# A decoder trunk in f32 on one core: the gated mixer's value strips as seven block products, and block sums added by a transfer

## The diff under test

Both value strips become summed strips. In six strips of layer 1 (`gla_qk` second, both of `gla_v`, both of `gla_r`, `mix_out1` second) the sum F4 = B22 + S, no longer made by VectorE, comes by a GpSimd transfer that loads B22 from HBM again and adds it to the buffer of B12, once S is done; F2 is computed from B22 and S. The chain of the gates is placed anew among the operations of the two value strips and the first output gate strip, the scores are computed behind the first plain chunk of that strip, and some buffers are moved. (The buffers' places and the counts for loads are left out here.)

```diff
+    loaded_sums = []
+    LOADED_SUMS = ("gla_qk", "gla_v", "gla_r", "mix_out1")
     STRIPS = FF // NB
+
+    def added(g, form):
+
+        before = 4 * g - sum(1 for k in loaded_sums if k < g)
+        return before + (("S", "F2", "F6") if g in loaded_sums else ("S", "F4", "F2", "F6")).index(form) + 1
+
+    def f4_landed(g):
+
+        return 16 * (loaded_sums.index(g) + 1)
...
-            stage("gla_v", (False, False))
+            stage("gla_v", (True, True))
...
+            def sum_f4(name, i, w, col0=0):
+
+                st = strip_of(name, i)
+                col = col0 + (2 * i + 1) * NB
+                pool.wait_ge(add_done, added(st.g, "S"))
+                pool.dma_start(wide[(st.n + B12) % WIDE][:].rearrange("p (k n) -> p k n", k=4),
+                               w[NB:2 * NB, col:col + NB].rearrange("(k p) n -> p k n", p=P),
+                               accum_op=ALU.add).then_inc(f4_in, 16)
...
-                    pool.wait_ge(e_used, 3)
+                    sum_f4("gla_qk", 1, odd_w_in)
+                    sum_f4("gla_v", 0, odd_w_in, 2 * GH * GK)
+                    sum_f4("gla_v", 1, odd_w_in, 2 * GH * GK)
+                    sum_f4("gla_r", 0, odd_w_in, 2 * GH * GK + GH * GV)
+                    pool.wait_ge(sc_raw, 2 * GH)
                     pool.dma_start(gnorm_sb[:], gnorm.partition_broadcast(P)).then_inc(gnorm_in, 16)
-                    pool.wait_ge(sc_raw, 2 * GH)
-                    for t, q0 in ((0, 0), (1, P)):
-                        part = gla_sc[:, :, t, q0:T]
-                        nc.gpsimd.affine_select(out=part, in_=part, compare_op=ALU.is_ge, fill=0.0, base=0,
-                                                pattern=[[0, GH], [1, T - q0]], channel_multiplier=-1)\
+                    for part, n_q in ((slice(0, T), T), (slice(T, T + P), P)):
+                        nc.gpsimd.affine_select(out=gla_sc[:, :, part], in_=gla_sc[:, :, part],
+                                                compare_op=ALU.is_ge, fill=0.0, base=0,
+                                                pattern=[[0, GH], [1, n_q]], channel_multiplier=-1)\
                             .then_inc(sc_done, 1)
+                    sum_f4("gla_r", 1, odd_w_in, 2 * GH * GK + GH * GV)
...
+                    sum_f4("mix_out1", 1, odd_w_out)
...
-                act.wait_ge(add_done, 4 * g + 2)
+                if g in loaded_sums:
+                    act.wait_ge(f4_in, f4_landed(g))
+                else:
+                    act.wait_ge(add_done, added(g, "F4"))
                 hi(c + 4, wide[(st.n + B12) % WIDE][:])
...
-                    natural(v_strips[0], gv, 0, v_strips[1], take_k, exp_state, scale=rst, before_7=exp_chunks)
-                    natural(v_strips[1], gv, 2 * NB, r_strips[0], exp_query, scale=rst)
-                    pl = plan["gla_s"]
-                    act.wait_ge(e_used, 3)
-                    for h in range(GH):
-                        act.wait_ge(work_full[WORK + h], pl["rf"] + 1)
-                        nc.scalar.activation(gla_sc[:, h, 0, :], ps[:, WORK + h, 0:T], ACT.Copy)\
-                            .then_inc(sc_raw, 1)
-                        nc.scalar.activation(gla_sc[:, h, 1, P:T], ps[:, WORK + h, T + P:2 * T], ACT.Copy)\
-                            .then_inc(sc_raw, 1)
-                        act.wait_ge(sc_raw, 2 * h + 2)
-                        act.sem_inc(bank_free[WORK + h], 1)
+                    natural(v_strips[0], gv, 0, v_strips[1], take_k, at_end=lambda: (exp_chunks(), exp_state()), scale=rst)
+                    natural(v_strips[1], gv, 2 * NB, r_strips[0], at_end=exp_query, scale=rst)
+
+                    def take_scores():
+                        act.wait_ge(e_used, 4)
+                        for h in range(GH):
+                            act.wait_ge(work_full[WORK + h], plan["gla_s"]["rf"] + 1)
+                            nc.scalar.activation(gla_sc[:, h, 0:T], ps[:, WORK + h, 0:T], ACT.Copy)\
+                                .then_inc(sc_raw, 1)
+                            nc.scalar.activation(gla_sc[:, h, T:T + P], ps[:, WORK + h, T + P:2 * T], ACT.Copy)\
+                                .then_inc(sc_raw, 1)
+                            act.wait_ge(sc_raw, 2 * h + 2)
+                            act.sem_inc(bank_free[WORK + h], 1)
 
                     r0, r1 = r_strips
-                    rest11(r0, gr[:, 0, NB:2 * NB], gr[:, 1, NB:2 * NB], scale=rst)
+                    rest11(r0, r_q[:], r_p5[:], ((e_used, 3),), scale=rst, at_end=take_scores)
...
-                dve.wait_ge(add_done, 4 * g + 1)
-                add(b12, b22, b12)
-                dve.wait_ge(add_done, 4 * g + 2)
-                add(b11, b12, b11)
+                dve.wait_ge(add_done, added(g, "S"))
+                if g in loaded_sums:
+                    add(b11, b22, w_sum[:, (c + 1) % W_SLOTS, :])
+                else:
+                    add(b12, b22, b12)
+                    dve.wait_ge(add_done, added(g, "F4"))
+                    add(b11, b12, b11)
                 before_2()
                 lo(c + 1, w_sum[:, (c + 1) % W_SLOTS, :])
                 second()
...
+                        dve.wait_ge(e_used, 3)
...
-                    rest8(v0, lambda: (take_k(), scans(range(4))), take_m1(v0, 0, gv[:, 1, 0:NB], rst),
-                          lambda: (scans(range(4, 8)), centred()))
+                    rest11(v0, take_k, lambda: scans(range(4)), lambda: (scans(range(4, 8)), centred()))
                     state_gates()
-                    chunk_forms()
-                    lead(v_strips[1], state_keys, take_m1(v0, 1, gv[:, 1, NB:2 * NB], rst))
-                    natural(v_strips[1], gv, 2 * NB, r_strips[0],
-                            lambda: (state_queries(), decayed_queries()), scale=rst)
-                    r0, r1 = r_strips
-                    natural(r0, gr, 0, r1, scale=rst)
+                    v1, (r0, r1) = v_strips[1], r_strips
+                    lead(v1, nothing, lambda: right_banks(
+                        v0, (gv[:, 0, NB:2 * NB], gv[:, 1, NB:2 * NB]), rst))
+                    rest11(v1, nothing, chunk_forms, state_keys)
+                    lead(r0, nothing, lambda: right_banks(
+                        v1, (gv[:, 0, 3 * NB:], gv[:, 1, 3 * NB:]), rst))
+                    rest11(r0, state_queries, decayed_queries)
+                    lead(r1, nothing, lambda: right_banks(r0, (gr[:, 0, NB:2 * NB], gr[:, 1, NB:2 * NB]), rst,
+                                                          (r_q[:], r_p5[:])))
...
-                    quad(v0, 0, rest)
-                    quad(v0, 1)
-                    quad(v1, 0)
-                    quad(v1, 1)
-
-                    pl = plan["gla_s"]
-                    pe.wait_ge(e_used, 3)
-                    decayed = {(0, 2): 0, (1, 3): 1, (0, 3): 2}
-                    for h in range(GH):
-                        b = WORK + h
-                        emptied(b, pl)
-                        for ck in range(NCH):
-                            for cq in range(2 * (ck // 2), NCH):
-                                rows = slice(CH * (ck % 2), CH * (ck % 2 + 1))
-                                col = (ck // 2) * T + cq * CH
-                                for d in range(2):
-                                    t = 2 * h + d
-                                    if ck >= cq:
-                                        lhs, rhs = ki[:, t, ck, :], qi[:, t, cq, :]
-                                    else:
-                                        lhs = qk[:, 8 + t, ck * CH:(ck + 1) * CH]
-                                        rhs = qk[:, t, cq * CH:(cq + 1) * CH] if cq == ck + 1 else \
-                                            qd[:, decayed[ck, cq], t, :]
-                                    ins = mm(ps[rows, b, col:col + CH], lhs, rhs, d == 0, d == 1)
-                        ins.then_inc(work_full[b], 1)
+                    strip11(v0, "gla_qk", after_0=rest)
+                    strip11(v1, "gla_qk")
+
+                    def chunk_scores():
+                        pl = plan["gla_s"]
+                        pe.wait_ge(e_used, 4)
...
-                    strip11(r0, "gla_qk")
+                    strip11(r0, "gla_qk", after_7=chunk_scores)
```

More of the change, by code:

```diff
@@ L82, in stage @@
             pl["strips"].append(st)
+            if summed and name in LOADED_SUMS:
+                loaded_sums.append(st.g)
             for k in range(8 if sets is None else DOWN_LOADS):
                 if summed and k == B11:
-                    slot_free.append((1, 4 * st.g + 4))
+                    slot_free.append((1, added(st.g, "F6")))
                 elif sets is not None and k == B_LOAD + B11:
-                    slot_free.append((1, 4 * second_group(st).g + 4))
+                    slot_free.append((1, added(second_group(st).g, "F6")))
                 elif sets is not None and k >= B_LOAD:
@@ L231, in build @@
         rst_row = place("rst_row", [T], F32, area + 38 * KB)
```

(54 more changed lines are left out.)

## The program it belongs to

```python
def gla_chunked(q, k, v, g):
    ...
    b = jnp.cumsum(chunks(g), axis=3)
    b_ref = b[:, :, :, L // 2:L // 2 + 1]
    b_last = b[:, :, :, L - 1:]
    qi = q * jnp.exp(b - b_ref)
    ki = k * jnp.exp(b_ref - b)
    scores = jnp.einsum('bhnld,bhnmd->bhnlm', qi, ki)
    scores = jnp.where(causal, scores, 0.0)
    o_intra = jnp.einsum('bhnlm,bhnme->bhnle', scores, v)
    q_inter = q * jnp.exp(b)
    k_state = k * jnp.exp(b_last - b)
    ...

def odd_mixer(h, w_in, gate_w, gate_b, gnorm, w_out):
    proj = h @ w_in
    q, k, v, r, a = jnp.split(proj, [K, 2 * K, 2 * K + V, 2 * K + 2 * V], axis=-1)
    g = jax.nn.log_sigmoid((a @ gate_w + gate_b).astype(F32)) / GLA_GATE_NORMALIZER
    o = gla_chunked(q, k, v, g)
    o = rmsnorm(o, gnorm) * jax.nn.silu(r)
    return o.reshape(B, S, V) @ w_out
```

## The kernel as it stood

| what | value |
|---|---|
| time, median of 3 (lowest to highest) | 2819.96 us (2819.96 to 2820.09) |
| span of the profiled execution (its own time beside it) | 2819.1 us (2819.96 us) |
| TensorE busy | 2805.5 us, 100% |
| VectorE busy | 2385.6 us, 85% |
| ScalarE busy | 1683.7 us, 60% |
| GpSimd busy | 57.9 us, 2% |
| read from and written to HBM | 572.08 MB, 20.97 MB |
| granted TensorE clock | nine tenths or more in all 40 slices |

### Profiler output for the unedited kernel

One profiled execution on the slowest core, in us unless ns is written; L12 is line 12 of the kernel. 1 busy time (PEld: TensorE's weight loads), 2 busy tenths in 40 slices (PEclk: granted clock), 3 DMA queues, 4 the chain that ended last, 5 costly groups with the idle time before them and its releaser, 6 DMA issues. The chain is left out here.

```text
span 2819.1 us, 31970 instructions
## 1 busy us (share of the span) xinstructions
PE 2805.5 (100%) x12912; PEld 2331.8 (83%) x12912; DVE 2385.6 (85%) x1570; ACT 1683.7 (60%) x1461; POOL 57.9 (2%) x112
## 2 busy tenths in 40 slices
PE   9999999999999999999999999999999999999998
PEld 8888888888888888888888888778888888888887
DVE  7988787799599988989888777899599889889987
ACT  6666555556366656657565765556456566556654
POOL 0000000000000000000000000000000000000000
PEclk9999999999999999999999999999999999999999
DMA  7674755656556456446648554656555565465654
GB/s 269 238 279 166 274 194 191 239 209 240 193 209 224 177 196 239 177 182 231 216 182 293 186 194 168 236 181 234 215 210 196 191 239 197 170 230 198 235 194 149
DMA packets 274690, 595.13 MB, mean 211 GB/s; under 512 B 9024, under 2 KB 9056, under 8 KB 269168
## 3 DMA queue, kind: packets, MB, share of 16 engines
q1 hardware_dynamic: 267968, 532.72, 53.0%
q0 software_dynamic: 5696, 49.88, 4.5%
q10 hardware_dynamic: 880, 10.49, 1.0%
HBM read 572.08 MB, written 20.97 MB: 210 GB/s over the span
## 5 line engine op out<-in xcount | busy, mean ns | idle before, releaser
L1326 DVE TENSOR_TENSOR w_lo<-wide,w_hi 128x2048 fp32r<-128x2048 f32 x574 | 1299.5, 2289 | 259.1 <-ACT w_hi L667 256.5
L667 ACT ACTIVATE w_hi<-wide 128x2048 fp32r<-128x2048 f32 x574 | 1094.0, 1916 | 510.8 <-PE ps L2189 361.8
L2189 PE MATMUL ps<-w_hi,act_hi 128*128 128x512 f32 x3096 | 822.7, 390 | 0.7 <-ACT w_hi L686 0.5
L2189 PE MATMUL ps<-w_lo,act_hi 128*128 128x512 f32 x3092 | 818.2, 389 | 0.5 <-DVE w_lo L1326 0.5
L2189 PE MATMUL ps<-w_hi,act_lo 128*128 128x512 f32 x3092 | 817.6, 389 | 0.0
L2189 PEld LDWEIGHTS ps<-w_lo,act_hi 128*128 128x128 f32 x3092 | 580.1, 188 | 122.3 <-DVE w_lo L1326 1.9
L2189 PEld LDWEIGHTS ps<-w_hi,act_lo 128*128 128x128 f32 x3092 | 580.3, 188 | 120.9
L2189 PEld LDWEIGHTS ps<-w_hi,act_hi 128*128 128x128 f32 x3096 | 578.7, 188 | 120.4 <-issue 2.1
L1330 DVE TENSOR_TENSOR wide<-wide,wide 128x2048 f32<-128x2048 f32 x141 | 323.0, 2291 | 6.5
L667 ACT ACTIVATE w_hi<-w_sum 128x2048 fp32r<-128x2048 f32 x47 | 90.3, 1921 | 116.9 <-DVE w_sum L1330 101.0
L1330 DVE TENSOR_TENSOR w_sum<-wide,wide 128x2048 f32<-128x2048 f32 x47 | 107.6, 2290 | 37.4 <-PE ps L2189 37.4
(11 more groups left out here) (306 smaller groups left out, 1881.9 us busy)
## 6 DMA issues: line engine op xcount, KB each, us to landing
wide<-in_ffn_w_gate SPq DMA_DIRECT2D x88, 1024.0 KB, 8.1
wide<-in_ffn_w_up SPq DMA_DIRECT2D x88, 1024.0 KB, 7.4
wide<-in_ffn_w_down SPq DMA_DIRECT2D x88, 1024.0 KB, 7.2
wide<-in_odd_w_in SPq DMA_DIRECT2D x48, 1024.0 KB, 5.3
wide<-in_xattn_wv SPq DMA_DIRECT2D x32, 1024.0 KB, 7.0
wide<-in_even_w_in SPq DMA_DIRECT2D x32, 1024.0 KB, 7.3
wide<-in_xattn_wq SPq DMA_DIRECT2D x32, 1024.0 KB, 6.4
wide<-in_xattn_wo SPq DMA_DIRECT2D x32, 1024.0 KB, 6.5
```

The costliest lines, as they stand in the source:

```text
L667: nc.scalar.activation(w_hi[:, c % W_SLOTS, :], src, ACT.Copy).then_inc(hi_done, 2)
L1326: nc.vector.tensor_tensor(w_lo[:, c % W_SLOTS, :], src, w_hi[:, c % W_SLOTS, :].bitcast(F32), ALU.subtract).then_inc(lo_done, 2)
L2189: return nc.tensor.matmul(dst, lhs, rhs, start=start, stop=stop, skip_group_check=loose)
```

## Expected

TensorE was taken to bound the kernel: 5.4 us saved on products against 9 us of late residuals gave about +3.5 us, taken down to +2. Predicted: 2822 us, between 2814.3 and 2833.

## On the chip

The kernel needs nearly the same time, 0.38% more.

| what | before | after |
|---|---|---|
| time, median | 2819.96 us | 2831.12 us |
| ratio, 95% interval | 1 | 1.0038 [1.0027, 1.0050] |
| span of the profiled execution | 2819.1 us | 2828.3 us |
| products and other matmuls on TensorE | 12912 | 12888 |
| VectorE busy | 2385.6 us | 2403.0 us |

The kernel is slower by 11.2 us, though TensorE has the 24 products fewer that the change was to save.

What follows compares the result with a forecast made beforehand.

Steps and rivals of the forecast that it cites:

- an adding transfer that lands late: Several strips: strongest way to a different time; the adding transfer takes 20 us, is late, and the kernel takes about 2835 us.
- 24 products fewer save 5.4 us: Both value strips: each drops from 192 products to 180 at 0.227 us each, taking 5.4 us off TensorE's path.
- VectorE has some 43 us of work in the first value strip: First value strip: 31 us of residuals and sums plus some 11 us of gate chain, in a 41 us strip.
- the second strip's lead: Second value strip: waits on ScalarE's three exponentials of 1.92 us and the state gates between them; about 7 us late there.
- come about 2 us late in the first value strip and 7 us in the second: Value strips: VectorE's residuals 4 to 7 about 2 us late in the first, 7 us late in the second; +9 us.
- The sum, +3.5, was taken down to +2: Whole kernel: -5.4 + 9 gives about +3.5 us, lowered to +2 because placements tend to overstate waits.
- Outside the value strips nothing changes: Four other relieved strips: they gain nothing, as TensorE doesn't wait for VectorE in them; no term in the sum.
- The clock, which the sum put at nothing: Whole kernel: the sum, -5.4 + 9 us, has no term for a change of TensorE's clock.

Runs made afterwards that it cites:

- all three moves: Changed kernel with first value strip's and keys' right banks taken ahead of residuals 1 and 2, and ScalarE's gate strip wait moved to its write: 2825.05 us, 1.0017.

## Afterwards

### Why the range held the time, and where the sum was wrong

The forecast was 2822 us, a loss of 2 us, most likely within 0.2% of the kernel before, in a range to 2833 us. Measured were 2831.12 us, a loss of 11.2 us or 0.38%. The path to the loss was foreseen and its size was not. That the range held the time is in part luck: the one way to a time near its upper end that the prediction names, an adding transfer that lands late, is not what happened.

**The main cause.** In seven block products a value strip asks 14 operations of 2.2 us of VectorE, and the gate chain stays in the same strips. VectorE goes through both strips almost without a gap (90 of 98 us busy, where it was 79 in the same stretch of the kernel before), and TensorE waits where VectorE is behind. That is shown from both sides: with some 15 us of VectorE's gate chain left out (that kernel does not compute the reference's gates), and the order and every wait kept, the kernel took 2819.65 us instead of 2831.12; with the six sums that the transfers make put back on VectorE, three of them in these strips and the first gate strip, 2835.02 us. Filling a 4.0 us hole in VectorE's work, by letting ScalarE make one conversion ahead of three exponentials, brought 2826.33 us.

Point by point:

- *24 products fewer save 5.4 us.* The trace has 24 matmuls fewer (12912 to 12888), at 0.227 us each. The saving by itself was not measured; the kernel with the short gate chain, which ends level with the one before while 3.9 us of new waits are left in it, is in line with it.
- *VectorE has some 43 us of work in the first value strip, and the second strip's lead (its first conversions and residuals) waits for ScalarE's exponentials.* Right: VectorE was busy for 45 us from the first strip's first residual to the end of the state gates, and the hole of 4.0 us is that wait. It ends a chain of VectorE's centring, ScalarE's two exponentials, VectorE's state gates and ScalarE's third exponential.
- *Residuals (the low parts that VectorE subtracts) come about 2 us late in the first value strip and 7 us in the second, 9 us in all.* The size was right, the place wrong. TensorE waited 2.5 us in the first value strip for what VectorE takes from the keys' PSUM banks, ran 1.5 us longer at half pace behind that wait, and waited 5.2 us in the second strip for the bank that VectorE empties of the first: 9.2 us. In the kernel in which only a wait of ScalarE in the later gate strip was moved, it waited 2.5 and 6.5 us there, with no half pace between: 9.0 us. Both banks stand behind residuals 1 and 2 in VectorE's order. Which operation the wait falls on is a matter of order, how long it is in all hardly is: with the value strip's banks taken earlier the kernel took 2830.82 us, with the keys' banks taken earlier 2831.19 us, and most of the wait came back on residuals or at the border of the strips.
- *The sum, +3.5, was taken down to +2 because placements by hand overstate waits.* These did not: 9 us were placed, 9.0 and 9.2 us measured. The step took 1.5 us off a term that was right.
- *Outside the value strips nothing changes: the other strips with a sum less gain nothing, as TensorE doesn't wait for VectorE in them.* This is the step that failed, in the first output gate strip. ScalarE waited there for 6.0 us, ahead of a write to a buffer that was free, for VectorE's state queries, which only the next write needs; the conversion and the snapshot (a copy from bank to bank) behind it were late, and TensorE waited 3.3 us. With that wait moved to the write that needs it the kernel took 2826.15 us, 5.0 us less. This part of the loss is order, and can be had back without taking work from any engine.
- *The clock, which the sum put at nothing.* Behind the 5.2 us wait the granted clock was 0.50, and 16 products took 2.8 us more than at full pace.
- *The sum after the fact:* -5.4 + 9.2 + 2.8 + 3.3 = +9.9 us, against 9.2 us by the spans of the two profiled executions, from which its terms are read (11.2 us by the medians).
- *An adding transfer that takes 20 us as the way to a slower kernel.* It landed in 8.6 us, issue to landing. ScalarE did wait for the one in the second value strip, for 2.4 us, but TensorE was held up by the banks at that time. Without the six transfers the kernel was 3.9 us slower. The chain of waits in the profile leads through this transfer, since it ends at about the same time as what TensorE waited for; but with the banks taken earlier VectorE emptied them at 1679.28, 2 us after the transfer was issued and 6.7 us before ScalarE went on behind it, so they do not wait for it.

Two things stay open. Whether the stretch at 1.2 GHz would have been spared by giving TensorE other work in the 5.2 us was not tried. And ScalarE's two changes of order, which alone gave back 5.0 and 4.8 us, were not tried in one kernel, so how much of the loss order could give back with VectorE's work left as it is remains unknown.

### What to carry to other kernels

A scheme that trades TensorE's products for sums and residuals has to be costed on the engine that pays: here 12 products (2.7 us) a strip against six VectorE operations (13 us), in a strip whose VectorE also carried the gate chain. When a wait of the bottleneck is read off a trace, look at whether the engine named was itself idle ahead of the release: if it worked back to back, moving the operation here only moved the wait (2830.82 and 2831.19 us), and less work or a filled hole helped (2819.65 and 2826.33 us); if it was waiting, find the wait that holds more than it must (2826.15 us). A wait that is new on TensorE costs more than its length when the clock falls behind it, unless a later wait takes the loss up (from the keys' transposes to the border of the value strips TensorE took 48.66 us with half pace on the way, and 48.66 us in another kernel without it). And a loss is not confined to the strips that were changed: the gate strip behind them, which got a piece of the chain, lost 3.3 us.

### What the runs showed of the hardware

- TensorE ran at half pace behind its longest waits: 1.70 us for four 512-column products, 425 ns each, at a granted clock of 0.50, against 0.91 us, 227 ns each, at 1.00. The Trainium skill (TensorE: Matmul & The Clock Gate, Part 1) puts the start-to-start distance of such products at 426.7 ns at 1.2 GHz and 215.7 ns at 2.4 GHz; the trace agrees at the lower level and is 11 ns above it at the upper one.
- The same wait didn't always bring the half pace. Behind the 2.5 us wait for the keys' banks it came in the profiled execution of the changed kernel (eight transposes took 1.94 us) and not in that with the value strip's banks taken earlier, where the wait was 2.50 us and the transposes took 1.06 us; the 3.3 us wait of the gate strip was followed by it in the latter and not in the former. At the border of the value strips a wait of 2.06 us left the granted clock at 1.00 (the value strip's banks taken earlier), one of 2.04 us was followed by 0.50 between 1682 and 1684 (all three moves) and one of 2.43 us by 0.55 (the early conversion). Some of the spread between executions (2828.85 to 2832.82 us in the kernel with the value strip's banks taken earlier) may come from this; that is argued, not shown.
- A 1 MB transfer that adds to what lies in SBUF landed in 8.6 us, median of five, beside 7.3 us for a plain 1 MB store on the same queue (10.2 us for that store in the kernel before).
